# Casting the retention state to bf16 on ScalarE, in the slot of its update, instead of on VectorE

### What is the reference?

```python
h = rms_norm(x, pre_mix_w); p = h @ w_in            # q, k, v, g | B, C, hc
scores = einsum('bnihd,bnjhd->bnhij', q, k) * dmat
intra  = einsum('bnhij,bnjhe->bnihe', scores, v)
upd    = einsum('bnjhd,bnjhe->bnhde', k * to_end, v)
s_next = g_chunk * s + upd                          # scan over chunks, 4 heads of 128 x 128
cross  = einsum('bnihd,bnhde->bnihe', q, s_prev) * from_start
o = rms_norm(intra + cross, ret_norm_w) * silu(g)
x = x + rms_norm(concat[o, conv part] @ w_out)
# then a ConvFFN: gelu(dwconv(h2 @ w_up)) * (h2 @ w_gate) @ w_down
```

### What does the change do?

The cast of the state leaves VectorE's list and goes into ScalarE's, in the same slots, behind the copy of the transposed `q` and ahead of the sum of squares. ScalarE waits there for the update (`s_Sh`) and gives `s_S`, as VectorE did.

```diff
@@ VectorE, extras(t, n), if n in SUP @@
                     x.then_inc(s_Sh, 1)
-                    e.wait_ge(s_Sh, 4 * t + s + 1)
-                    e.tensor_copy(out=S_bf[:, (4 * t + s + 1) % 2], in_=S2[:, 0]).then_inc(s_S, 1)
                 if n in RAH:
@@ ScalarE, extras(t, n) @@
                 if n in QTR:
                     s = QTR.index(n)
                     head_copy(4 + s, t, qT[:, :, s * 128:(s + 1) * 128])
+                if n in SUP:
+                    s = SUP.index(n)
+                    e.wait_ge(s_Sh, 4 * t + s + 1)
+                    e.activation(out=S_bf[:, (4 * t + s + 1) % 2], in_=S2[:, 0], func=AF.Copy).then_inc(s_S, 1)
                 if n in RSQ:
```

### What does the profiler show before the change?

One profiled execution on the slowest core, in us unless ns is written; L12 is line 12 of the kernel. 1 busy time (PEld: TensorE's weight loads), 2 busy tenths in 40 slices (PEclk: granted clock), 3 DMA queues, 4 the chain that ended last, 5 costly groups with the idle time before them and its releaser, 6 DMA issues.

```text
span 2044.5 us, 34320 instructions; the slowest of 8 cores (2021.2 to 2044.5 us)
## 1 busy us (share of the span) xinstructions
PE 1944.0 (95%) x10334; PEld 911.0 (45%) x10334; DVE 1091.0 (53%) x1923; ACT 826.5 (40%) x1669; POOL 544.9 (27%) x1003
## 2 busy tenths in 40 slices
PE   4798999898898999999999999999999999999998
PEld 2344445444344444444444454444444444444443
DVE  6844645448454574376267337527726725743542
ACT  3444434345344553254155225415505514532431
POOL 4543644536444121022022002102201201210100
PEclk9999999999999999999999999999999999999999
DMA  9755465666869794376167337617716734742521
GB/s 181 170 138 100 93 132 76 140 135 129 188 111 183 263 312 142 113 240 196 58 218 211 99 101 246 184 65 249 233 62 193 246 106 164 230 144 94 154 83 64
DMA packets 148598, 319.34 MB, mean 156 GB/s; under 512 B 72680, under 2 KB 74544, under 8 KB 148416
## 3 DMA queue, kind: packets, MB, share of 16 engines
q1 hardware_dynamic: 139328, 284.64, 45.9%
q0 software_dynamic: 9088, 32.51, 11.3%
HBM read 281.64 MB, written 77.34 MB: 176 GB/s over the span
## 4 chain that ended last, share of the span: by engine, by line
PE 84%; DMA 7%; DVE 3%; POOL 3%; issue 2%; ACT 1%; DVEq 0%; ACTq 0%; POOLq 0%; SPq 0%
PE GA L600 15%; PE RR L600 14%; PE GB L600 13%; PE GB L615 11%; PE RR L615 5%; PE GA L615 5%; DMA f_d<-po 5%; PE GA L549 4%; PE GB L549 3%; PE GA L554 3%; PE GB L554 3%; PE GB L566 1%; DMA slab<-w_in 1%; PE GA L566 1%; PE PX L402 1%
## 5 line engine op out<-in xcount | busy, mean ns | idle before, releaser
L955 DVE SCALAR_TENSOR_TENSOR yc<-tmp,cvec,yc 128x512 f32<-128x512 f32 x256 | 192.2, 751 | 258.5 <-ACT yc L1188 258.3
L600 PE MATMUL GA<-hT,slab 128*128 128x512 bf16 x1408 | 321.0, 380 | 0.0
L600 PE MATMUL RR<-hT,slab 128*128 128x512 bf16 x1408 | 320.0, 379 | 0.0
L600 PE MATMUL GB<-hT,slab 128*128 128x512 bf16 x1280 | 290.9, 379 | 0.0
L1342 POOL COPY tmp<-halo_f 128x2 f32<-128x2 f32 x256 | 123.4, 482 | 464.5 <-DVE yc L959 464.5
L600 PEld LDWEIGHTS GA<-hT,slab 128*128 128x128 bf16 x1408 | 136.3, 98 | 161.7 <-issue 1.4
L600 PEld LDWEIGHTS RR<-hT,slab 128*128 128x128 bf16 x1408 | 136.0, 98 | 161.0
L959 DVE SCALAR_TENSOR_TENSOR yc<-tmp,cvec,yc 128x512 f32<-128x512 f32 x256 | 189.9, 742 | 0.8
L600 PEld LDWEIGHTS GB<-hT,slab 128*128 128x128 bf16 x1280 | 123.6, 98 | 146.4
L910 DVE TENSOR_SCALAR st_y<-st_y 128x1 f32<-128x1 f32 (+1 forms) x33 | 5.1, 153 | 341.6 <-ACT junk L1171 341.6
L1157 ACT ACTIVATE qrot<-yc 128x512 bf16<-128x512 f32 x256 | 161.1, 629 | 16.3 <-DVE yc L959 16.2
(11 more groups left out here) (359 smaller groups left out, 3099.2 us busy)
## 6 DMA issues: line engine op xcount, KB each, us to landing
slab<-wug_d SPq DMA_DIRECT2D x256, 512.0 KB, 4.4
f_d<-po SPq DMA_DIRECT2D x32, 512.0 KB, 5.7
wug_d<-w_ug POOLq DMA_DIRECT2D x32, 512.0 KB, 6.5
xr<-xp SPq DMA_DIRECT2D x32, 512.0 KB, 6.1
x_d<-xr SPq DMA_DIRECT2D x32, 512.0 KB, 5.7
xr<-x_d SPq DMA_DIRECT2D x32, 512.0 KB, 4.1
yp<-xr SPq DMA_DIRECT2D x32, 512.0 KB, 2.6
xa<-xp SPq DMA_DIRECT2D x30, 512.0 KB, 5.9
```

What stands on the lines that cost most here:

```text
L600: x = e.matmul(pair[:, u * 512:(u + 1) * 512], lhsT=wugv[:, q % NWUG, u, k, :], rhs=hT[:, t % 2, :, k, :], start=(k == 0), stop=(k == 7))
L955: e.scalar_tensor_tensor(out=a, in0=up[:, 1:513], scalar=fwc(c, 1), in1=a, op0=ALU.mult, op1=ALU.add).then_inc(s_a1, 1)
```

### How long did it take before?

| | before |
|---|---|
| time, median of 3 runs | 2048.81 us (2047.79 to 2082.44) |
| the profiled execution: its own time, its span | 2046.01 us, 2044.5 us |
| spans of the eight cores | 2021.2 to 2044.5 us |
| PE busy | 1944.0 us (95%) |
| DVE busy | 1091.0 us (53%) |
| ACT busy | 826.5 us (40%) |
| POOL busy | 544.9 us (27%) |
| chain that ended last, by engine | PE 84%, DMA 7%, DVE 3%, POOL 3%, issue 2%, ACT 1% |

### What was predicted before the run?

The prediction took the mixer as bound by TensorE. Losses of 8 to 10 us over eight tiles, less a little of the 3.1 us wait for `Pm`, gave plus 6 us: 2055 us, range 2046 to 2068 us.

### Did it help?

New time over old: 1.0087, so slower.

| | after | before |
|---|---|---|
| time, median | 2066.82 us (2063.1 to 2068.1, 4 runs) | 2048.81 us |
| ratio to before | 1.0087, 95% interval 1.0063 to 1.0112 | |
| the profiled execution: its own time, its span | 2063.1 us, 2061.6 us | 2046.01 us, 2044.5 us |
| PE, DVE, ACT, POOL busy | 1948.3, 1073.4, 843.0, 546.2 us | 1944.0, 1091.0, 826.5, 544.9 us |
| chain, by engine | PE 77%, DMA 7%, DVE 5%, POOL 4%, issue 4%, ACT 3% | PE 84%, DMA 7%, DVE 3%, POOL 3%, issue 2%, ACT 1% |

The kernel became 0.9% slower, 18 us, within the 2% band. VectorE lost 17.6 us of work and ScalarE got 16.5 us, so the work went over about one for one. TensorE's own work moved by 4 us. What grew is the part of the chain that is not TensorE's.

The account below looks back on a forecast made before the run.

Parts of the forecast that it names:

- The relief of VectorE is slack, and so is the length of the cast on ScalarE: Mixer: VectorE gives up 32 casts, some 14 us, nearly all slack; ScalarE takes on about 19 us, off the path by length.
- What stands behind the first wait of a tile comes 2.6 us later: ScalarE's list in the update's slot: it stands until the update, casts for 0.6 us, everything behind about 2.6 us later.
- VectorE makes up idle time, and the next `Pm` ends 0.9 us later: VectorE between `z` and the next `Pm`: some idle time made up, `Pm` ends about 0.9 us later.
- TensorE's loss is that of `Pm`: TensorE in the mixer: most of the 0.9 us by which `Pm` ends later becomes a wait of TensorE.
- The second step loses less than half of the first, the later ones nothing: Per tile: 0.9 us lost once, less than half again in the second step; slots 25 and 29 likely without such a hold.
- 8 to 10 us, of which some comes back: 6 us: Eight tiles cost about 8 to 10 us; a little of the 3.1 us waiting for `Pm` may return; likeliest plus 6 us.

### Why the prediction had the cause right and the loss too small

The prediction was 2055 us, 6 us more than before; measured were 2066.82 us, 18 us more (ratio 1.0087, 1.0063 to 1.0112), near the upper end of the range given, 2046 to 2068 us. Slower was the right side, and the cause is the one named: in the slot of the update ScalarE stands until VectorE has made it, and everything behind it in ScalarE's list comes late. ScalarE waited 100.6 us ahead of the 32 casts. With the cast kept on ScalarE but put into slots where the update is long done, the ratio was 0.9989 (0.9965 to 1.0013). With nothing but the wait put on ScalarE, and the cast left on VectorE, it was 1.0082 (1.0050 to 1.0114). So the hold makes the loss, and neither the work that ScalarE took on nor the shorter list of VectorE shows in the time.

What failed is how much of the hold reaches TensorE. The prediction let 0.9 us of the first hold's 2.6 us through to TensorE; with that hold alone 1.98 us a tile came through, and with all four 2.33 us. It missed a wait for a buffer on the one way that it followed, and it missed a second way, over GpSimd.

Point by point. Each tile has four steps, and TensorE opens a step with the `k v` matmul, which makes the step's part of the state; it waits there for VectorE's masked scores `Pm`.

- *The relief of VectorE is slack, and so is the length of the cast on ScalarE.* Right where the cast does not stand behind a wait: with the cast late on ScalarE a tile's retention stretch, from the first to the fourth `k v` matmul, was 23.59 us against 23.72 us before. The relief was put at 14 us; VectorE's busy time fell by 17.6 us, and that too gained nothing. The Trainium skill, page "Perfetto Trace Analysis", section "Optimizing Scalar/DVE Operations", says that moving work from VectorE to ScalarE may make sense if VectorE is saturated. The case agrees in that VectorE was 53% busy and the move by itself gained nothing.
- *What stands behind the first wait of a tile comes 2.6 us later.* Right: in one tile of the changed kernel the sum of squares, the `hc` eviction and VectorE's product `z` from it each came 2.63 to 2.64 us later, counted from the first step's matmul.
- *VectorE makes up idle time, and the next `Pm` ends 0.9 us later.* This is the step that failed. `Pm` came 1.85 us later. Between `z` and `Pm` VectorE makes the gate product, ahead of which it had stood idle for 1.48 us before; of that it made up only 0.78 us. For the tanh of the gate, which this product needs, writes the buffer that `z` still has to read, so it waited another 0.94 us (417.19 us in the trace), a wait that the prediction did not have. With buffers of its own for the tanh, the step from the first to the second `k v` matmul fell from 10.08 to 9.32 us in an ordinary tile, against 8.24 us before: 1.08 us more in that tile and 0.92 us more in the mean of seven tiles and eight cores (9.36 against 8.44 us), near the 0.9 us predicted.
- *TensorE's loss is that of `Pm`.* This failed too, and weighs more. The convolution products also stand behind the wait, and they lead over two additions and a power on GpSimd to `ret_b`, the step's output on VectorE, and behind that, on VectorE, to the next update, for which ScalarE is held again. That way had no idle time worth the name: before, VectorE already waited 0.70 us for GpSimd there, and after, `ret_b` and the next update each came 2.62 us later. With the tanh's buffers parted the tile's stretch stayed at 26.01 us (26.05 in the changed kernel), ratio 1.0075 (1.0039 to 1.0112). So easing the one way gained nothing. That it is the way through GpSimd which carries the hold then is read from the timelines; no run took it out.
- *The second step loses less than half of the first, the later ones nothing.* Too little for the second: from the first to the second `k v` matmul a tile lost 1.58 us, from the second to the third 1.08 us, and from the third to the fourth it got 0.33 us back. That the first hold is the main one was right: with only the first step's cast held in its slot and the other three late, the stretch was 25.70 us, 1.98 of the 2.33 us that the change added, and the ratio 1.0053 (1.0029 to 1.0077).
- *8 to 10 us, of which some comes back: 6 us.* The term was 0.9 us and a part of that again per tile; it measured 2.33 us in seven tiles and 2.9 us in the first, 19.2 us. And nothing of TensorE's wait for `Pm` came back: it went from 4.2 to 12.6 us, and a wait of 11.7 us for the `q` copies, which the sum left out, was new.

What stays open is the share of the cast behind the wait. The wait alone brought 1.71 of the 2.33 us a tile; that the rest is the 0.54 us which the cast holds ScalarE's list is argued and was not run by itself.

### What carries over to other kernels?

When work moves to an engine that is half idle, ask when its input is ready on the other engine and what stands behind it in the list. Everything behind a wait there pays for it: in the slot shown ScalarE waited 5.69 us where it had been idle for 3.59 us before, and with the cast all that followed came 2.6 us later. Over the kernel it cost 18 us, where the work itself cost nothing. Follow the delay along every way out of the held engine, the ones over buffers that are written again and over third engines too: here a second way carried the loss as well, and easing the first one gained nothing. The same cast up to two slots later, where the update is done, costs nothing.

### What did the runs show of the hardware beyond that?

In the kernel before, VectorE's cast took 0.43 us in 17 of its 32 executions and 0.52 to 1.51 us in the other 15; in the changed kernel ScalarE's took 629 to 632 ns in all 32. One of the long ones, in the timeline of before:

```profile
420.96 1.27 POOL L1301 TENSOR_TENSOR yc<-yc,xr 128x512 f32<-128x512 f32 x1 [5.13 <-ACT xr L1091]
...
421.43 1.08 DVE L772 CAST S_bf<-S 128x512 bf16<-128x512 f32 x1
```

The cast is recorded from 421.43 to 422.51 us, some 0.3 us beyond the end of GpSimd's addition at 422.23 us, which fits a cast that had to stand until then. All 32 casts show the same: each of the 15 long ones began while such an addition ran on GpSimd and ended some 0.28 us after it, 16 of the short ones met no work of GpSimd, and the last was under way when an addition began. The Trainium skill, page "SBUF — State Buffer", section "Who interferes with whom", says that a cast on VectorE can also take the port pair which VectorE shares with GpSimd, and that the later of the two then blocks until the other is done; these rows agree for the cast as the later one.

The spans of the eight cores differ by 23 us in one execution of the kernel before (2021.2 to 2044.5 us), though their retention stretches agree to 0.05 us a tile (23.70 to 23.75). The difference lies between the tiles: those stretches came to 377.2 us on one core and 398.4 us on another. Most of that is TensorE's wait for the eviction of the mixer's output: up to 690 us it came to 9.8 us on the core with the shortest span and to 28.7 us on the one with the longest. The eviction in turn waited for the store of an earlier one, here in the timeline of ScalarE before:

```profile
617.53 1.02 ACT L1003 ACTIVATE po<-GA 128x1024 f32<-128x1024 f32 x1 [12.01 <-DMA f_d<-po]
```
